# Norms worked in two halves of tokens in a fused two-block transformer kernel

### What does this kernel compute?

```python
def rms_norm(x, g):
    y = x * lax.rsqrt(jnp.mean(x * x, axis=-1, keepdims=True) + NORM_EPS)
    return y * g
def layer_norm(x, g, b):
    mu = jnp.mean(x, axis=-1, keepdims=True)
    var = jnp.mean(jnp.square(x - mu), axis=-1, keepdims=True)
    return (x - mu) * lax.rsqrt(var + LN_EPS) * g + b

# first block
h = rms_norm(x, g_mix)                 # norm 0, then the projections
...                                    # attention with top-k, convolution, memory attention, gates
x = x + merged @ w_o
h = rms_norm(x, g_ffn)                 # norm 1, then the gated feed-forward (w_up, w_down)
x = x + (silu(gate) * val) @ w_down
x = rms_norm(x, g_final)               # norm 2, then the second block's projections
# second block
k, v = split(mem_2 @ w_mem_kv_2)       # the "memory tiles", independent of x
...                                    # stick-breaking and memory attention
x = layer_norm(ALPHA * x + y @ w_out, ln_mix_g, ln_mix_b)                      # norm 3
x = layer_norm(ALPHA * x + square(relu(x @ w_up)) @ w_down, ln_ffn_g, ln_ffn_b) # norm 4, the output
```

### Which lines change?

Each norm is worked in two halves of 512 tokens (norm 2 has whole tiles ahead of it, but goes half by half behind the squares). The last tiles ahead of norms 1, 3 and 4 (two, two and four) are computed first for tokens 0 to 511 and then for tokens 512 to 1023, and evicted, squared and summed by half. The first two tiles behind norms 0 to 3 take half 0 of both tiles first (the second tile four blocks behind the first, except in norm 0) and then half 1 of one and of the other. The sums, roots, spreads and scalings are issued per half between these. In norm 0 the input is loaded by halves and its squares are summed by matmuls of ones alone, without VectorE's additions. The memory tiles of the second block move behind the last down product, into norm 2.

```diff
-T_KV2 = T_FF + FULL * FF_TILES
-T_REST = T_KV2 + 4
-T_MEM2 = T_REST + 2 * REST + KB // 2
+T_REST = T_FF + FULL * FF_TILES
+T_KV2 = T_REST + 2 * REST + KB // 2
+T_MEM2 = T_KV2 + 4
...
+NORM_SPLIT = (None, 2, 0, 2, 4)
...
-            for c in range(4):
-                sp.dma_start(x_in[:, 2 * c:2 * c + 2, :], io["x_t"][:, 2 * c:2 * c + 2, :]).then_inc(x_loaded[c], 16)
-            for r in range(RAW):
-                sp.dma_start(raw[:, r, :], io["w_stream"][r]).then_inc(weights_loaded[r], 16)
+            for h in range(2):
+                for c in range(4):
+                    sp.dma_start(x_in[:, 2 * c:2 * c + 2, cols(h)], io["x_t"][:, 2 * c:2 * c + 2, cols(h)]
+                                 ).then_inc(x_loaded[h][c], 16)
+                sp.dma_start(raw[:, h, :], io["w_stream"][h]).then_inc(weights_loaded[h], 16)
...
+            def first_two(t, u, ready, sums=None, spread=None, sums_at=2, spread_at=6, lag=4):
+
+                for n in range(KB + lag):
+                    if n == sums_at and sums is not None:
+                        sums()
+                    if n == spread_at and spread is not None:
+                        spread()
+                    for m in range(2):
+                        b = n - lag * m
+                        if not 0 <= b < KB:
+                            continue
...
+                        if m == 0:
+                            pe.wait_ge(ready, b + 1)
+                        half_product(t + m, dense[:, (u + m) % 2, cols(0)], a_hi, a_lo, 0, b, b + 1, KB)
+                for m in range(2):
+                    for b in range(KB):
+                        if m == 0:
+                            pe.wait_ge(ready, KB + b + 1)
+                        last = half_product(t + m, dense[:, (u + m) % 2, cols(1)], a_hi, a_lo, 1, b, b + 1, KB)
+                    last.then_inc(tile_done, 1)
...
+            def last_two(norm, t, u, sums):
+
+                for m in range(2):
+                    pe.wait_ge(sums_free[(u + m) % 2], (u + m) // 2)
+                    pe.wait_ge(weights_split, t + m + 1)
+                    half_product(t + m, half_bank(norm, KB - 2 + m, 0), a_hi, a_lo, 0, 0, KB, KB).then_inc(half_tile, 1)
+                o = half_bank(norm, KB - 2, 1)
+                half_product(t, o, a_hi, a_lo, 1, 0, 3, KB)
+                sums(0)
+                half_product(t, o, a_hi, a_lo, 1, 3, KB, KB).then_inc(tile_done, 1)
+                spread(norm, 0)
+                half_product(t + 1, half_bank(norm, KB - 1, 1), a_hi, a_lo, 1, 0, KB, KB).then_inc(tile_done, 1)
...
-            rms()
+            first_sums(0)
+            spread(0, 0)
...
-                    two_tiles(t, t, parts["h"][1])
+                    first_two(t, t, parts["h"][1], lambda: first_sums(1), lambda: spread(0, 1), 4, 7, 0)
...
+            feed(T_REST, U_REST, 2 * REST, hidden, REST, (0, 0), None, FULL * FG)(0)
             for n in range(4):
+                if n == 1:
+                    for h in range(2):
+                        square_sums(2, h)
+                if n == 3:
+                    for h in range(2):
+                        spread(2, h)
                 tile(T_KV2 + n, U_KV2 + n, hi=m_hi, lo=m_lo, width=MEM, ready=parts["mem2"][1] if n == 0 else None)
-            feed(T_REST, U_REST, 2 * REST, hidden, REST, (0, 0), None, FULL * FG)(0)
-            rms()
-            two_tiles(T_MEM2, U_MEM2, parts["x2"][1])
+            first_two(T_MEM2, U_MEM2, parts["x2"][1])
```

VectorE's order in norm 1, between the halves (norms 3 and 4 are built alike):

```diff
+            own_sums(1, 0)
+            inverse_roots(1, 0)
+            add_out(KB - 2, 1)
+            for k in range(KB):
+                scale_ring(k, 0)
+                if k:
+                    low_part(k - 1, 0, third(k - 1), "h2")
+                if k == 3:
+                    add_out(KB - 1, 1)
+                    add_square(1, KB - 2, 1)
+                if k == 5:
+                    own_sums(1, 1)
+                if k == 6:
+                    inverse_roots(1, 1)
+            low_part(KB - 1, 0, third(KB - 1), "h2")
+            for k in range(KB):
+                scale_ring(k, 1)
+                if k:
+                    low_part(k - 1, 1, third(k - 1), "h2")
```

More of the change, by code:

```diff
@@ new lines, in first_two, with sum_part, spread @@
+                for m in range(2):
+                    for b in range(KB):
+                        if m == 0:
+                            pe.wait_ge(ready, KB + b + 1)
+                        last = half_product(t + m, dense[:, (u + m) % 2, cols(1)], a_hi, a_lo, 1, b, b + 1, KB)
+                    last.then_inc(tile_done, 1)
+            def sum_part(src, c, at, start, stop):
+                return pe.matmul(side[:, at, c], ones[:, :], src[:, c], start=start, stop=stop)
+            def spread(norm, h):
+                pe.wait_ge(diag_ready, 2 * norm + h + 1)
+                pe.matmul(side[:, 0 if norm >= 3 else 1, cols(h)], ones[:, :], T[:, 2, cols(h)], start=True, stop=True
+                          ).then_inc(spread_ready, 1)
@@ new lines, in first_sums, with square_sums @@
+            def first_sums(h):
+                for k in range(KB):
+                    pe.wait_ge(x_squared, KB * h + k + 1)
+                    src = x_squares[:, k, :] if h else T[:, k // 2, cols(k % 2)]
+                    last = pe.matmul(side[:, 0, cols(h)], ones[:, :], src, start=k == 0, stop=k == KB - 1)
+                last.then_inc(sum_ready, 1)
+            def square_sums(norm, h):
+                pe.wait_ge(added, added_before(norm, KB - 2, h) + 1)
+                sum_part(T[:, 3, :], cols(h), 0, True, False)
+                pe.wait_ge(squares, squares_before(norm, KB - 1, h) + 1)
+                sum_part(T[:, (KB - 1) % 2, :], cols(h), 0, False, True).then_inc(sum_ready, 1)
@@ L500, in memory_squares @@
             def memory_squares():
                 for k in range(KB):
[L502 to L537, removed]
+                    pe.wait_ge(mem_squared, k + 1)
@@ L889, in _ @@
         def _(act):
[L890 to L924, removed]
@@ L933, in _ @@
+            root(0, 1)
+            for k in range(KB):
+                high(0, k, 1, x_in[:, k, :], "h")
+            act.wait_ge(mem_loaded, 16)
+            for k in range(KB):
+                act.activation(mem_squares[:, k, :], m_in[:, k, :], ACT.Square).then_inc(mem_squared, 1)
             for t in range(T_KI, T_MEM):
@@ new lines, in add_square, with add_residual @@
+            def add_square(norm, k, h):
+                c = cols(h)
+                dve.wait_ge(squares, squares_before(norm, k, h) + 1)
+                if k > 1:
+                    dve.wait_ge(added, added_before(norm, k, h))
+                dve.tensor_tensor(T[:, 3, c], T[:, 3, c], T[:, k % 2, c], ALU.add).then_inc(added, 1)
+            def add_residual(norm, k, h, u):
+                c = cols(h)
+                out_evicted(dve, norm, u, k, h)
+                if k == 1:
+                    emptied(dve, u)
+                if k > 1:
+                    dve.wait_ge(summed, summed_before(norm, k, h))
+                dve.tensor_tensor(T[:, 2, c], x_res[:, 0, c] if k == 1 else T[:, 2, c], x_res[:, k, c], ALU.add
+                                  ).then_inc(summed, 1)
@@ new lines, in _ @@
+            low_part(KB - 1, 0, x_in[:, KB - 1, :], "h")
+            inverse_roots(0, 1)
+            for k in range(KB):
+                scale_input(k, 1)
+                if k:
+                    low_part(k - 1, 1, x_in[:, k - 1, :], "h")
+            low_part(KB - 1, 1, x_in[:, KB - 1, :], "h")
+            dve.wait_ge(mem_loaded, 16)
+            dve.wait_ge(mem_sum, 1)
+            for n in range(2):
+                q = slice(P * n, P * n + P)
+                last = dve.tensor_tensor_reduce(out=T[:, 2, q], in0=side[:, 0, q], in1=ident[:, :], scale=1.0, scalar=0.0,
+                                                op0=ALU.mult, op1=ALU.add, accum_out=own_sum[:, n:n + 1])
@@ new lines, in _ @@
+            last.then_inc(mem_own, 1)
+            dve.wait_ge(mem_std, 1)
+            dve.reciprocal(rstd[:, 0:2], std[:, 0:2])
+            dve.drain()
+            for n in range(2):
+                last = dve.tensor_scalar(T[:, 2, P * n:P * n + P], ident[:, :], rstd[:, n:n + 1], None, ALU.mult)
+            last.then_inc(mem_diag, 1)
+            dve.wait_ge(mem_spread, 1)
+            for k in range(KB):
+                dve.scalar_tensor_tensor(m_in[:, k, :], m_in[:, k, :], par("g_mem", k), side[:, 1, 0:MEM], ALU.mult, ALU.mult
+                                         ).then_inc(mem_scaled, 1)
+                if k:
+                    low((m_hi[:, k - 1, :], m_lo[:, k - 1, :]), k - 1, m_in[:, k - 1, :], "mem", k)
@@ new lines, in add_out @@
+            def add_out(k, h):
+                if k % (KB // 2) == 0:
+                    dve.wait_ge(x_back, 32 if k else 16)
+                if h != 0:
+                    dve.wait_ge(tile_done, T_WO + k + 1)
```

(52 more changed lines are left out.)

520 lines of the change are left out of this document (349 added, 171 removed).

### Where does the old version spend its time?

How to read it: one execution, slowest core, us unless ns; L and a number is a source line. 1 busy time by engine, 2 the same in 40 slices (tenths; PEclk the granted TensorE clock), 3 DMA queues, 4 the chain that set the end, 5 groups by cost and what they waited for, 6 DMA issues and landing times.

```text
span 3179.0 us, 35178 instructions
## 1 busy us (share of the span) xinstructions
PE 2945.3 (93%) x13338; PEld 2381.2 (75%) x13338; DVE 1697.7 (53%) x2259; ACT 755.1 (24%) x1320; POOL 1168.0 (37%) x649
## 2 busy tenths in 40 slices
PE   5977999998999899999999779999888999999996
PEld 3765878885778688888888567887676888888885
DVE  4475899985562533232332547888937333333327
ACT  3154000003531211011111245666613000000002
POOL 2320334441024233433444414555532443334331
PEclk9978999996999899999999889999988999999998
DMA  3110112221031011111112110000020111111111
GB/s 136 40 34 14 47 65 81 79 79 66 1 135 71 29 51 47 47 53 46 46 47 66 53 67 27 21 27 27 21 80 27 53 47 48 51 46 46 53 46 60
DMA packets 42300, 165.39 MB, mean 52 GB/s; under 512 B 4688, under 2 KB 5968, under 8 KB 40656
## 3 DMA queue, kind: packets, MB, share of 16 engines
q1 hardware_dynamic: 35568, 129.31, 12.1%
q10 hardware_dynamic: 6624, 34.61, 2.8%
HBM read 147.12 MB, written 16.78 MB: 52 GB/s over the span
## 4 chain that ended last, share of the span: by engine, by line
PE 81%; DVE 10%; issue 5%; ACT 2%; POOL 1%; DVEq 1%; DMA 1%; ACTq 0%; SPq 0%; POOLq 0%
PE dense L457 22%; PE dense L458 21%; PE dense L461 21%; DVE stay L1654 2%; PE dense L799 2%; PE side L708 2%; PE dense L800 2%; PE dense L801 2%; PE dense L718 1%; PE dense L635 1%; PE side L837 1%; DVE a_lo L1319 1%; DVE T L1263 1%; ACT T L977 1%; PE side L497 1%
## 5 line engine op out<-in xcount | busy, mean ns | idle before, releaser
L366 POOL TENSOR_TENSOR w_hi<-raw,zero 128x1024 fp32r<-128x1024 f32 x210 | 404.6, 1926 | 1586.7 <-PE dense L461 1475.4
L457 PE MATMUL dense<-a_hi,w_hi 128*128 128x512 f32 x2192 | 864.9, 395 | 42.4 <-DVE a_lo L1319 20.0
L458 PE MATMUL dense<-a_lo,w_hi 128*128 128x512 f32 x2192 | 860.7, 393 | 0.0
L461 PE MATMUL dense<-a_hi,w_lo 128*128 128x512 f32 x2192 | 681.1, 392 | 0.0
L368 POOL TENSOR_TENSOR w_lo<-raw,w_hi 128x1024 fp32r<-128x1024 f32 x210 | 530.6, 2527 | 16.5
L457 PEld LDWEIGHTS dense<-a_hi,w_hi 128*128 128x128 f32 x2192 | 416.2, 190 | 140.2 <-issue 40.2
L458 PEld LDWEIGHTS dense<-a_lo,w_hi 128*128 128x128 f32 x2192 | 416.1, 190 | 87.6 <-issue 1.2
L461 PEld LDWEIGHTS dense<-a_hi,w_lo 128*128 128x128 f32 x2192 | 415.6, 190 | 87.9
L457 PE MATMUL dense<-b_hi,w_hi 128*128 128x512 f32 x864 | 338.8, 392 | 5.4 <-DVE T L1567 2.5
L458 PE MATMUL dense<-b_lo,w_hi 128*128 128x512 f32 x864 | 336.3, 389 | 0.0
L1547 DVE TENSOR_TENSOR x_res<-x_res,dense 128x1024 f32<-128x1024 f32 x104 | 126.9, 1220 | 332.8 <-PE dense L461 331.1
(11 more groups left out here) (241 smaller groups left out, 3933.0 us busy)
## 6 DMA issues: line engine op xcount, KB each, us to landing
raw<-in_w_stream SPq DMA_DIRECT2D x231, 512.0 KB, 3.4
x_in<-in_x_t SPq DMA_DIRECT2D x4, 1024.0 KB, 8.7
spill_gate<-T ACTq DMA_DIRECT2D x8, 512.0 KB, 2.7
spill_part<-gates ACTq DMA_DIRECT2D x8, 512.0 KB, 2.6
back<-spill_gate ACTq DMA_DIRECT2D x8, 512.0 KB, 3.7
back<-spill_part ACTq DMA_DIRECT2D x8, 512.0 KB, 4.7
x_res<-in_x_t ACTq DMA_DIRECT2D x2, 2048.0 KB, 8.6
spill_x<-x_res ACTq DMA_DIRECT2D x1, 4096.0 KB, 12.6
```

The costliest lines, as they stand in the source:

```text
L366: pool.tensor_tensor(w_hi[:, r % 2, :], raw[:, r, :], zero[:, 0:1].broadcast_to([P, D]), ALU.add).then_inc(weights_rounded, 1)
L457: pe.matmul(o, w_hi[:, slot, w], hi[:, k, x], start=b == 0, stop=False)
L458: pe.matmul(o, w_hi[:, slot, w], lo[:, k, x], start=False, stop=False)
L461: last = pe.matmul(o, w_lo[:, slot, w], hi[:, k, x], start=False, stop=stop)
```

### How fast was the old version?

| | before |
|---|---|
| median of 3 runs | 3177.89 us |
| the profiled execution's own time | 3180.83 us |
| its span | 3179.0 us |
| TensorE matmul busy | 2945.3 us (93%) |
| VectorE busy | 1697.7 us (53%) |
| ScalarE busy | 755.1 us (24%) |
| GpSimd busy | 1168.0 us (37%) |
| mean granted TensorE clock | 0.957 |
| share of the chain that ended last: TensorE, VectorE | 81%, 10% |
| norm 0, first dense product behind it starts at | 48.47 us |
| norm 1, first product behind it starts at | 1055.24 us |
| norm 2, the same | 1827.07 us |
| norm 3, the same | 2437.06 us |

### What did the forecast say?

TensorE was taken to bound nearly all of the kernel, stopping only around the norms. Gains of 19 (start), 15, 14 and 15 (middle norms) and 9 us (end) made 72, rounded down to 68: 3110 us, range 3080 to 3145.

### Did it help?

Change in run time: -0.27%.

The changed kernel takes 3170.5 us, the median of 9 runs (3164.58 to 3172.82), against 3178.13 us for the kernel before (9 runs, 3171.79 to 3183.56). The ratio is 0.9973 with a 95% interval of 0.9963 to 0.9983: faster by 0.27%, or about 8.6 us, where 68 us were forecast. The profiled execution of the changed kernel is the fastest of its nine: they run from 3164.58 us at a mean granted clock of 0.959 to 3172.82 us at 0.956, and the kernel before was profiled at 0.957. So the traces say where a stretch changed; what a cause is worth is taken from the ratios of timed runs.

A forecast was written before the change was run, and what follows sets the result against it.

The forecast's parts named there:

- the price of the new waits: TensorE runs dry 3 to 5 us in each middle norm; total rounded from 72 to 68 us for added waits.
- That much of a norm's chain leaves TensorE's path: At the norms, one half's sum, root, spread and scaling run while TensorE works on the other 512 tokens.
- That the halves add waits of only some 4 us in all: Over the whole kernel, the gain of 72 us was rounded down to 68 for waits that the halves add.
- 15 us at norm 1: Norm after the attention block: 15 us gained of 16.2 + 3.2 plus the slow matmuls, less the dry time.
- 15 us at norm 3: Third of the three middle norms, which held 19.4 us before: 15 us gained.
- a half block priced at 1.3 us of VectorE: Scaling a half block at the norms takes VectorE about 0.65 us, with the low part 1.3 us.
- The start: Ahead of the first products: about 19 us gained, since TensorE sums the squares and half of x suffices.
- Norm 2: Second middle norm: 14 us gained, since the four memory tiles, some 14 us in their old place, fill it.
- The end: Behind the last product: 9 us gained, with about 16 half operations of VectorE and one chain of sums remaining.
- The way to a slower kernel: VectorE's mixed order holds TensorE every block, clock low: some 10 us more per middle norm, 3205 us; slower 0.03.

The follow-up runs named there:

- the lighter norm 3: Mean subtraction and bias addition left out of norm 3 in the changed kernel: 3157.36 us, ratio 0.9924 to the kernel before.

### Why was the prediction wrong?

The forecast was 3110 us, 68 us less than before, with a range from 3080 to 3145. The kernel got faster, but by 8.6 us, one eighth of that.

The step that failed is the price of the new waits. The forecast took 3 to 5 us off each middle norm for half blocks that come too slowly, and 4 us off the whole sum (72 rounded down to 68) for waits that the halves add. The main cause of the small gain is that the new order of VectorE's and TensorE's work made waits of its own, which ate what the halving had freed. For the three middle norms the forecast had 44 us of gain. The traces show 4.7 us of it, and TensorE, from the output product of the attention block to the third tile behind norm 1, around norm 2 and around norm 3, sat idle for 46.6 us before and 46.1 us after. With two sources of these waits removed, both described below, the kernel took 3151.9 us, 16.8 us less than the changed one. Such differences, here and below, come from the ratios of timed runs to the kernel before on the same chip, not from the medians side by side, and are known to about 6 us. Point by point:

- **That much of a norm's chain leaves TensorE's path: right.** The first dense product starts at 27.3 us instead of 48.5, and TensorE's waits of 4.1 us for the diagonals and 3.8 us for the first block at norm 1 have gone (a new one of 4.07 us for the sums of half 1 stands there).
- **That the halves add waits of only some 4 us in all: wrong, shown by runs at two places.** The change took away the offset of four blocks between the first two tiles of the attention block's output product, which lies ahead of norm 1 and is no part of the halving. The forecast didn't price it. TensorE waited 6.39 us for a PSUM slot and then 3.19 us for weights; with the offset put back alone the kernel took 3162.1 us, 12.4 us less. The second place is behind norm 1. The first tile now ends earlier than the second, so the splits of GpSimd start earlier, and the eight subtractions of the second block's memory on VectorE, which took 2.8 us before, fall on them and take 10.55 us. The third tile waited 8.24 us, where the forecast had rightly seen a wait of 3.19 us for a weight split go. With these subtractions made ahead of norm 1 the kernel took 3156.4 us, 11.8 us less; with them and the offset together 3151.9 us, 16.8 us less.
- **15 us at norm 1: not reached in the changed kernel, right in size without these two waits.** From the last tile ahead of the attention block's output product to the end of the third tile behind norm 1, the traces show 184.9 us before, 188.2 us in the changed kernel and 168.7 us with the offset back and the subtractions made early: 16.2 us less than before. In the changed kernel the stretch is 3.3 us longer than before.
- **15 us at norm 3, with a half block priced at 1.3 us of VectorE: wrong, 1.8 us in the traces.** A layer norm has a third operation of VectorE on every half block, the subtraction of the mean, which the price leaves out: the three take 2.2 us by their means, and half blocks came every 1.86 us. Four of these subtractions also stand ahead of the reciprocal, and with them the making of the diagonals fell on a weight split and took 4.14 us instead of 0.88, so TensorE waited 4.79 us for the spread. With the mean's subtraction and the bias left out of that norm the changed kernel got 15.6 us faster and the kernel before only 2.9 us, so this work costs much more in halves. In the traces 4.7 us of it lie in the chain ahead of the spread and 8.1 us behind it, of which 2.0 us are idle time and 6.1 us are the same matmuls at a higher granted clock (1.00 against 0.86). How much is due to the order of the chain and how much to the rate of the blocks was not separated by a run. The waits for half blocks themselves, 0.3, 3.1 and 5.5 us at norms 1, 2 and 3, are not far from the 3 to 5 us forecast.
- **The start, 19 us forecast, 6.8 us in the traces.** TensorE's idle time up to the end of the first two tiles did fall by 18.3 us, but its busy time rose by 11.5 us. The forecast gave the sums of the squares to TensorE and put their price at nothing. There are 24 more matmuls in the stretch, and the sums of the second half take 7.03 us between the products. VectorE, whose next operation in order was the diagonals of half 1, stood still until 42.27 us for them, and then blocks came at 1.26 us. These are readings of the trace; no run took one of them away.
- **Norm 2, 14 us forecast, 6.1 us in the traces.** The four memory tiles do fill the stretch, but 3.19 us wait ahead of them, 4.54 us for the diagonals, and 1.29 and 1.80 us for half blocks remain. Not tested by a run.
- **The end, 9 us forecast.** The last product is followed by 28.4 us (3134.1 to 3162.5) instead of 35.5, 7.1 us less; but the lead at the last product had fallen from 13.9 to 9.4 us by the sums and the spread of half 0 that stand between the last half products. Net 2.6 us.

The way to a slower kernel that the forecast named, in which VectorE's mixed order holds TensorE and the clock stays low, names the right mechanism. It was weighed only as a loss against the kernel before, with 3 chances in 100, and its milder form, in which it eats most of the gain, was left out of the range.

Not settled: the traces add up to 16.5 us and the medians to about 8. The profiled execution of the changed kernel lies 5.9 us below its median and that of the kernel before 2.7 us above its own, and within each kernel the shorter executions are on the whole those with the higher mean granted clock. Why the clock differs from one execution to the next stays open. Of the 59 us between forecast and measurement, runs account for the 16.8 us of the two places and show that the work left out of norm 3 costs 15.6 us; the start, norm 2 and the end are readings of the traces.

### What carries over to other kernels?

When a chain is halved to hide it, price the rate behind it too: what the feeding engine needs for one half block, with all that its program order puts between two of them, against what one consumer step takes. Where the feeder is slower, as here behind norm 3, the start moves much further than the end. Keep everything that the chain doesn't need, such as the mean's subtractions here, behind the reciprocal in the order.

Compare the order of every engine line by line for what changed besides the halving. A removed offset and eight small operations cost 16.8 us here, more than any one norm gained, and no row of the old profile had a price for them at their new place.

### What did the runs show of the hardware?

Some operations of VectorE are held while GpSimd works. The eight subtractions of 128x256, both inputs in SBUF, took 0.42 us each before and a median of 1.26, at most 2.61 us in the changed kernel (instructions of one line: min, median and max in ns, first and last start), while GpSimd split two weight tiles:

```profile
L1535 DVE TENSOR_TENSOR m_lo<-m_in,m_hi x8: 416/418/428, 1070.9 to 1073.2; 128x256 fp32r<-128x256 f32 x8
```

```profile
L1788 DVE TENSOR_TENSOR m_lo<-m_in,m_hi x8: 410/1260/2608, 1066.8 to 1076.9; 128x256 fp32r<-128x256 f32 x8
```

```profile
1066.75 1.89 POOL L425 TENSOR_TENSOR w_hi<-raw,zero 128x1024 fp32r<-128x1024 f32 x1 [20.80 <-PE dense L555]
1068.72 2.45 POOL L427 TENSOR_TENSOR w_lo<-raw,w_hi 128x1024 fp32r<-128x1024 f32 x1
```

Busy time of both engines tells how: 2.8 us for the subtractions alone and 8.67 us of GpSimd make 11.5 us, about the 10.55 us that they took. The Trainium skill, "SBUF — State Buffer", section "Who interferes with whom", says that a VectorE instruction with two SBUF inputs contends with a GpSimd instruction that reads SBUF; the trace agrees. By that section an instruction with at most one SBUF input, outside the two-port modes, doesn't contend, and the run with the memory parts made early agrees: two convolution steps that read PSUM, one SBUF tile and a column of scalars took 2.64 us, 1.32 each, right over a split, as they did elsewhere (1282 ns in the mean):

```profile
1068.09 2.64 DVE L1821 SCALAR_TENSOR_TENSOR T<-dense,tiny,T 128x1023 f32<-128x1023 f32 x2 [1.93 <-ACT T L1259]
```

```profile
1068.95 2.40 POOL L427 TENSOR_TENSOR w_lo<-raw,w_hi 128x1024 fp32r<-128x1024 f32 x1
```

Not every operation with one large SBUF input is free of it: the four diagonal matrices of half 0 in norm 3, each made from a 128x128 tile and a column of scalars, took 4.14 us over a split and 0.88 us where no split ran.

Half-size operations aren't half as long: 0.68 us for 512 columns and 1.22 us for 1024 in the same subtraction, so each carries about 0.14 us that does not shrink (2 x 0.68 - 1.22).

The clock goes with the waits. With the lighter norm 3 the stretch around it had a granted clock of 0.98 against 0.92, and 3.9 us idle (98.00 - 94.08) against 10.7 us (110.80 - 100.14): of the 12.8 us saved, 6.7 us are idle time and 6.1 us are the same matmuls done faster.
